# The second product of a chunked MLP in rounded parts, and a routing stage in another order

**Profile.** How to read it: one execution, slowest core, us unless ns; L and a number is a source line. 1 busy time by engine, 2 the same in 40 slices (tenths; PEclk the granted TensorE clock), 3 DMA queues, 4 the chain that set the end, 5 groups by cost and what they waited for, 6 DMA issues and landing times.

```text
span 2250.9 us, 27337 instructions
## 1 busy us (share of the span) xinstructions
PE 2044.6 (91%) x11199; PEld 1657.8 (74%) x11199; DVE 1340.7 (60%) x1791; ACT 836.6 (37%) x1050; POOL 262.0 (12%) x210
## 2 busy tenths in 40 slices
PE   4999899999999869999789999999999994999991
PEld 2687555699998658888547765648999984888881
DVE  2486345444454568888668843553354454888893
ACT  2225521200011247888432454121001212778771
POOL 2142010200000210000112401010000000001002
PEclk8999999999999869999889999999999995999996
DMA  9224710312314479999632244021312324899984
GB/s 348 81 113 171 268 42 1 113 38 75 128 42 168 171 298 406 410 412 403 261 136 79 104 199 151 10 75 38 113 38 94 124 85 159 334 412 408 417 331 159
DMA packets 95151, 417.17 MB, mean 185 GB/s; under 512 B 7545, under 2 KB 9641, under 8 KB 64177
## 3 DMA queue, kind: packets, MB, share of 16 engines
q1 hardware_dynamic: 71376, 331.89, 38.2%
q0 software_dynamic: 18864, 65.62, 7.8%
q10 hardware_dynamic: 4784, 17.87, 2.0%
HBM read 378.85 MB, written 36.50 MB: 185 GB/s over the span
## 4 chain that ended last, share of the span: by engine, by line
PE 85%; DVE 8%; ACT 3%; DMA 2%; issue 2%; POOL 0%; SPq 0%; DVEq 0%; POOLq 0%; ACTq 0%
PE ps L718 75%; PE ps L863 2%; PE ps L730 2%; PE ps L1176 1%; DMA work<-in_x_sample_dram 1%; ACT work L1441 1%; PE ps L1187 1%; DVE work L1781 1%; DVE k_low L1801 1%; DVE q_stacked L1796 1%; PE ps L928 1%; DVE work L1787 0%; DMA ring_lo<-y_dram,slots_u 0%; PE ps L773 0%; PE ps L1093 0%
## 5 line engine op out<-in xcount | busy, mean ns | idle before, releaser
L2177 DVE TENSOR_TENSOR expert_low<-ring_lo,expert_high 128x2048 fp32r<-128x2048 f32 x172 | 386.3, 2286 | 3.6 <-ACT expert_high L1576 3.6
L1576 ACT ACTIVATE expert_high<-ring_lo 128x2048 fp32r<-128x2048 f32 x172 | 326.3, 1914 | 108.9 <-PE ps L718 92.9
L718 PE MATMUL ps<-ring_lo,hT 128*128 128x512 f32 (+1 forms) x800 | 323.0, 560 | 14.0 <-ACT work L1487 5.4
L718 PEld LDWEIGHTS ps<-ring_lo,hT 128*128 128x128 f32 x800 | 151.4, 193 | 162.1 <-issue 157.2
L718 PE MATMUL ps<-expert_high,x_high 128*128 128x512 f32 x512 | 207.8, 406 | 9.2 <-DVE expert_low L2177 9.2
L718 PE MATMUL ps<-expert_high,x_low 128*128 128x512 f32 x512 | 202.6, 396 | 0.0
L718 PE MATMUL ps<-expert_low,x_high 128*128 128x512 f32 x512 | 201.2, 393 | 0.0
L1514 ACT ACTIVATE work<-ps 128x640 f32<-128x640 f32 x48 | 33.9, 706 | 441.6 <-PE ps L718 441.6
L718 PE MATMUL ps<-h_hi,w_hi 128*128 128x320 f32 x768 | 175.1, 309 | 2.7 <-POOL h_lo L2335 2.7
L718 PE MATMUL ps<-h_hi,slot_rounded 128*128 128x320 f32 x768 | 175.1, 309 | 0.0
L718 PE MATMUL ps<-h_lo,w_hi 128*128 128x320 f32 x768 | 174.9, 309 | 0.0
(11 more groups left out here) (303 smaller groups left out, 3700.3 us busy)
## 6 DMA issues: line engine op xcount, KB each, us to landing
ring_lo<-in_w_up_dram SPq DMA_DIRECT2D x64, 1024.0 KB, 8.0
ring_lo<-in_w_gate_dram SPq DMA_DIRECT2D x54, 1024.0 KB, 7.9
ring_lo<-in_w_down_dram SPq DMA_DIRECT2D x54, 1024.0 KB, 8.2
ring_lo<-in_w_in_dram SPq DMA_DIRECT2D x26, 2048.0 KB, 8.0
ring_lo<-in_w_mod_dram SPq DMA_DIRECT2D x24, 2048.0 KB, 12.5
y_dram<-branch ACTq DMA_DIRECT2D x32, 512.0 KB, 8.2
work<-in_w_down_dram SPq DMA_DIRECT2D x10, 1024.0 KB, 8.2
work<-in_w_gate_dram SPq DMA_DIRECT2D x10, 1024.0 KB, 8.2
```

What stands on the lines that cost most here:

```text
L718: return pe.matmul(out, lhsT, rhs, start=(k == 0), stop=(k == n - 1))
L1576: A(e_high[n % HIGH], e_raw[n % RAW], ACT.Copy).then_inc(ec_a.sem, 1)
L2177: TT(out=e_low[n % RAW], in0=e_raw[n % RAW], in1=e_high[n % HIGH].bitcast(F32), op=ALU.subtract).then_inc(el_v.sem, 1)
```

**Starting point.**

- time, median of 3 runs: 2254.87 us (2249.12 to 2256.53)
- profiled execution, its own time: 2252.73 us
- its span in the trace: 2250.9 us
- granted TensorE clock, mean: 0.952
- busy: TensorE matmul / weight load: 2044.6 us (91%) / 1657.8 us (74%)
- busy: VectorE / ScalarE / GpSimd: 1340.7 us (60%) / 836.6 us (37%) / 262.0 us (12%)
- chain that ended last: TensorE 85%, VectorE 8%, ScalarE 3%, DMA 2%

**Reference program.**

```python
def chunk_mlp(u, v, w_s, b_s, g_norm):
    B, S, _ = u.shape
    vn = rms_norm(v, g_norm).reshape(B, S // BLOCK, BLOCK, N_MLP_GROUPS, MLP_GC)
    f = jnp.einsum('gij,bnjgc->bnigc', w_s, vn) + b_s.T[None, None, :, :, None]
    return u * f.reshape(B, S, MLP_W).astype(u.dtype)

# trunk_layer: h (640 x 1024) times the columns mu and mv of w_in (512 each), then
cm = chunk_mlp(jax.nn.gelu(mu), jax.nn.gelu(mv), lw['w_spatial'], lw['b_spatial'], lw['mlp_norm'])

def route(h, w_router, b_router):
    scores = jax.nn.sigmoid(jnp.einsum('td,de->te', h, w_router))
    sel = (scores + b_router).reshape(T, N_EXPERT_GROUPS, EXPERTS_PER_GROUP)
    g_idx = jnp.argmax(jnp.sum(lax.top_k(sel, TOP_K)[0], axis=-1), axis=-1)
    in_group = jnp.take_along_axis(sel, g_idx[:, None, None], axis=1)[:, 0]
    _, loc = lax.top_k(in_group, TOP_K)
    eid = g_idx[:, None] * EXPERTS_PER_GROUP + loc
    ...
# moe_ffn: tokens sorted by expert into blocks of 128 (a token's rank in its expert gives its slot),
# each block through silu(x w_gate) * (x w_up), times w_down, then gathered back per token
```

**Change tried.** Four things change. (1) The mu product is computed from high and low parts, as 24 fp32r matmuls a tile in place of 8 f32 ones; ScalarE writes the high part of mu's weights into the slot that gr has left, GpSimd writes the low part over mu, and GpSimd's low parts of h are computed behind the mv products. (2) The ranks of all five tiles are accumulated in one row of PSUM by 7 matmuls in place of 20, and the first modulation group of the next layer is split around them, six of its eight steps ahead. (3) VectorE handles both choices of experts in one chain of double width, and takes the turned h2 of the former tile ahead of the norm of the present one. (4) Ahead of the first expert, VectorE computes the low parts of the first expert weights ahead of the low part of the gathered rows.

```diff
@@ last_read: who frees a slot
-                 "vr": (z_p, 5 * NT), "gr": (gr_p, NT), "mv": (m_p, NT), "mu": (m_p, 2 * NT),
+                 "vr": (z_p, 5 * NT), "gr": (m_p, 2 * NT), "mv": (m_p, NT), "mu": (m_p, 2 * NT),
@@ TensorE
+                def mu_product(tt):
+                    w(pe, m_a, l, NT + tt - 3)
+                    w(pe, zl_g, l, 4)
+                    w(pe, hh_v, l, 1)
+                    w(pe, hl_g, l, tt + 1)
+                    w_high, w_low = slot_r[slot_of[l, "gr"]], slot_r[slot_of[l, "mu"]]
+                    for k in range(KD):
+                        ks = slice(k * 512, (k + 1) * 512)
+                        for m, (hk, wk) in enumerate(((hi3, w_high), (hi3, w_low), (lo3, w_high))):
+                            i = mm(bank((NT + tt) % 4), hk[:, k, tok(tt)], wk[:, ks], 3 * k + m, 3 * KD)
+                    i.then_inc(m_p.sem, 1)
...
-                    mlp_product(1, "mu", tt)
+                    mu_product(tt)
...
-                    mod_group(l + 1, 0, 4)
+                    mod_group(l + 1, 0, 4, 0, 6)
                 w(pe, oh_v, l, 1)
-                for tt in range(NT):
-                    out = ps[:, 1, tt * NE:(tt + 1) * NE]
-                    for t2 in range(tt):
-                        mm(out, ones, r_oh[:, t2, :], t2, tt + 1)
-                    mm(out, before, r_oh[:, tt, :], tt, tt + 1)
-                for tt in range(NT):
-                    i = mm(ps[:, 1, 80:96], ones, r_oh[:, tt, :], tt, NT)
+                pe.matmul(ps[:, 1, 0:NT * NE], before, flat(r_oh), start=True, stop=False)
+                pe.matmul(ps[:, 1, NT * NE:(NT + 1) * NE], ones, r_oh[:, 0, :], start=False, stop=False)
+                for tt in range(NT):
+                    t1 = NT if tt == 0 else NT + 1
+                    i = pe.matmul(ps[:, 1, (tt + 1) * NE:t1 * NE], ones,
+                                  r_oh[:, tt, :].unsqueeze(1).broadcast_to([P, t1 - tt - 1, NE]),
+                                  start=False, stop=(tt == NT - 1))
                 i.then_inc(rk_p2.sem, 1)
+                if l + 1 < LAYERS:
+                    mod_group(l + 1, 0, 4, 6, KD)
@@ ScalarE, in the retention loop
+                    if tt == 2:
+                        act.wait_ge(full[slot_of[l, "mu"]], full_at((l, "mu")))
+                        A(slot_r[slot_of[l, "gr"]], slot[slot_of[l, "mu"]], ACT.Copy).then_inc(gr_a.sem, 1)
@@ VectorE
                 for tt in range(NT):
                     residual(1, tt)
-                    if tt == PROMPT:
+                    if tt >= 1:
+                        take_h2(tt - 1)
+                    norm_mid(tt)
+                    if tt == 2:
                         w(V, mod2p_in, l, 32)
                         gain_of(1)
-                    norm_mid(tt)
-                    if tt >= 1:
-                        take_h2(tt - 1)
...
-                for n in range(2):
-                    oh = (r_oh0, r_oh1)[n]
-                    dot(r_rank[n], ps[:, 1, 0:80].rearrange("p (t e) -> p t e", e=NE), oh)
-                    dot(r_ob, tiles_of(r_ex), oh)
-                    ... 12 steps for one choice, on 128 x 5 numbers and 128 x 140 for block_oh
+                step.do(TT(out=r_tmp2..., in0=ps[:, 1, 0:80]..., in1=r_ohs..., op=ALU.mult))
+                step.do(V.tensor_reduce(r_ranks, r_tmp2.rearrange("p (c e) -> p c e", e=NE), AX.X, ALU.add))
+                ... the same steps once, on 128 x 10 numbers and 128 x 280 for block_oh
                 for n in range(2):
                     TT(out=slot_oh[n], ..., op=ALU.is_equal).then_inc(tab_v.sem, 1)
...
-                rows_low(0)
                 for n in range(HIGH - 1):
                     low(n)
+                rows_low(0)
@@ GpSimd
+                w(G, gr_a, l, NT + 1)
+                for part in range(4):
+                    cs = slice(part * D, (part + 1) * D)
+                    i = G.tensor_tensor(out=slot_r[slot_of[l, "mu"]][:, cs], in0=slot[slot_of[l, "mu"]][:, cs],
+                                        in1=slot_r[slot_of[l, "gr"]][:, cs].bitcast(F32), op=ALU.subtract)
+                i.then_inc(zl_g.sem, 1)
                 w(G, hh_v, l, 1)
                 for tt in range(NT):
-                    w(G, m_p, l, NT + tt + 1)
+                    w(G, m_p, l, tt + 1)
                     low, high = ... tile tt of h_lo, h_hi
                     G.tensor_tensor(out=low, in0=h3[:, :, tok(tt)], in1=high.bitcast(F32), op=ALU.subtract
                                     ).then_inc(hl_g.sem, 1)
```

More of the change, by code:

```diff
@@ L310, in trunk @@
         zh_v = signal("z_high_parts", 3)
-        zl_g = signal("z_low_parts", 3)
+        zl_g = signal("z_and_mu_low_parts", 4)
         hr_g = signal("h_joined", 2 * NT)
@@ L341, in trunk @@
         gr_p = signal("gr_product", NT)
-        gr_a = signal("gr_silu", NT)
+        gr_a = signal("gr_silu_and_mu_high", NT + 1)
         o_p = signal("ret_out", NT)
@@ L613, in trunk @@
         slot_oh = [w_(8192 + NT * P * n, NT * P).rearrange("p (t s) -> p t s", t=NT) for n in range(2)]
+        block_ohs = w_(9472, 2 * NT * NTAB)
         block_oh = [w_(9472 + NT * NTAB * n, NT * NTAB).rearrange("p (t b) -> p t b", t=NT) for n in range(2)]
@@ L647, in trunk @@
         r_ei = take(branch, NT * 8).bitcast(U32).rearrange("p (t e) -> p t e", t=NT)
+        r_ohs, r_tmp2 = branch[:, 8 * T + 3 * NT * NE:8 * T + 5 * NT * NE], branch[:, 8 * T + 6 * NT * NE:8 * T + 8 * NT * NE]
         r_gf = take(branch, NT)
-        r_ef = [take(branch, NT) for _ in range(2)]
+        r_efs = take(branch, 2 * NT)
+        r_ef = [r_efs[:, NT * n:NT * n + NT] for n in range(2)]
         r_w = [take(branch, NT) for _ in range(2)]
         r_wn = [take(branch, NT) for _ in range(2)]
-        r_rank = [take(branch, NT) for _ in range(2)]
-        r_dest = [take(branch, NT) for _ in range(2)]
-        r_hi, r_ob, r_sum, r_fl = (take(branch, NT) for _ in range(4))
+        r_ranks, r_dests, r_hi, r_ob, r_fl = (take(branch, 2 * NT) for _ in range(5))
+        r_sum = take(branch, NT)
         r_cnt, r_ov, r_c0, r_c1, r_ex = (take(branch, NE) for _ in range(5))
@@ L657, in trunk @@
         r_eo = take(branch, OVER)
-        r_mod = [take(branch, NT) for _ in range(2)]
+        r_mods = take(branch, 2 * NT)
+        r_mod = [r_mods[:, NT * n:NT * n + NT] for n in range(2)]
         assert at[0] <= 6528, at[0]
@@ L718, in mm, with mod_group @@
                 return pe.matmul(out, lhsT, rhs, start=(k == 0), stop=(k == n - 1))
-            def mod_group(l, g, b):
-                pe.wait_ge(bias_in[min(g, 1)], (16 if g == 0 else 32) * (l + 1))
-                for k in range(KD):
+            def mod_group(l, g, b, k0=0, k1=KD):
+                for k in range(k0, k1):
                     key = ("mod", l, 4 * g + k // 2)
@@ L733, in mod_group @@
                         i.then_inc(mod_pc, 1)
+                if k1 < KD:
+                    return
+                pe.wait_ge(bias_in[min(g, 1)], (16 if g == 0 else 32) * (l + 1))
                 bias = mod_area(l, g)[0]
@@ L979, in mlp_product @@
                     i.then_inc(m_p.sem, 1)
+                hi3 = h_hi.rearrange("p (k t) -> p k t", k=KD)
+                lo3 = h_lo.rearrange("p (k t) -> p k t", k=KD)
+                def mu_product(tt):
[9 more added lines that the diff above has]
+                    i.then_inc(m_p.sem, 1)
                 state_product(0)
@@ L1042, in _ @@
                 w(pe, m_a, l, 2 * NT)
[L1043 to L1046, removed]
                 for br in range(3):
@@ new lines, in _ @@
+                step.do(TT(out=r_tmp2.rearrange("p (n t e) -> p n t e", n=2, t=NT),
+                           in0=ps[:, 1, 0:80].rearrange("p (t e) -> p t e", e=NE).unsqueeze(1).broadcast_to([P, 2, NT, NE]),
+                           in1=r_ohs.rearrange("p (n t e) -> p n t e", n=2, t=NT), op=ALU.mult))
+                step.do(V.tensor_reduce(r_ranks, r_tmp2.rearrange("p (c e) -> p c e", e=NE), AX.X, ALU.add))
+                step.do(TT(out=r_tmp2.rearrange("p (c e) -> p c e", e=NE), in0=r_ex.unsqueeze(1).broadcast_to([P, 2 * NT, NE]),
+                           in1=r_ohs.rearrange("p (c e) -> p c e", e=NE), op=ALU.mult))
@@ new lines, in _ @@
+                step.mark(V.tensor_reduce(r_ob, r_tmp2.rearrange("p (c e) -> p c e", e=NE), AX.X, ALU.add))
+                step.mark(TS(out=r_hi, in0=r_ranks, scalar1=float(P), scalar2=None, op0=ALU.is_ge))
+                step.do(TS(out=r_fl, in0=r_ranks, scalar1=float(P), scalar2=None, op0=ALU.is_ge))
+                for m in range(1, NT - 1):
+                    step.do(STT(out=r_fl, in0=r_ranks, scalar=full_blocks[:, m:m + 1], in1=r_fl, op0=ALU.is_ge,
+                                op1=ALU.add))
@@ new lines, in _ @@
+                step.mark(STT(out=r_mods, in0=r_fl, scalar=-float(P), in1=r_ranks, op0=ALU.mult, op1=ALU.add))
+                step.do(TT(out=r_ob, in0=r_ob, in1=r_efs, op=ALU.subtract))
+                step.do(TT(out=r_hi, in0=r_hi, in1=r_ob, op=ALU.mult))
```

(13 more changed lines are left out.)

**Outcome.** Faster: a run takes 1.8% less time than it did.

The changed kernel takes 2213.48 us (median of 4 runs, 2211.86 to 2214.94) against 2254.3 us before: a ratio of 0.9822 with a 95% interval of 0.981 to 0.9835. The profiled execution has a span of 2210.0 us, 40.9 us less than before.

The account below looks back on a forecast made before the run. The prediction took a chain of single waits, nearly all on the path that sets the end, as the bound. Gains of 14.5 + 4 + 11.5 + 2.4 + 4.4 = 37 us gave 2218 us, range 2207 to 2233.

Parts of the forecast that it names:

- MLP in rounded parts: Chunked MLP: mu products about 5.5 us each instead of 6.87, h_lo wait of 2.36 us gone; 9.1 us a layer.
- gate weights would come late: MLP: gate weights loaded behind mu's high part in gr's slot come 20 us a layer late; 2258 us, slower 0.02.
- VectorE 2 us late for the first MLP tile: First MLP tile: VectorE comes about 2 us after TensorE wants it, leaving 7 to 7.5 us a layer, 14.5 for two.
- The turned h2 taken ahead of the last norm: Routing: the last logits but one start about 2 us earlier, 4 us in two layers.
- Ranks of tokens by 7 matmuls in place of 20: Routing: rank products need about 3 us instead of 7.34 and 8.73; gains taken as 6 and 5.5 us.
- VectorE's chains for the two choices joined: Routing: joining saves perhaps 2.7 us, but TensorE's first table products become exposed; net 1.2 us a layer, 2.4 in all.
- Weight rests off the path: Between x_low and first expert: the weight rest of 2.21 us leaves each layer's path; 4.4 us in all.
- the step that called the gather's time free: Ahead of the first expert: the weight rest is done during the gather, with no cost counted for it.
- late expert weights: Expert halves behind the later last modulation piece come 20 us a layer late, losing the gain; 2258 us, slower 0.02.

**Why the forecast of 2218 us came near, and which of its steps failed.**

The main cause of the 40.8 us is that a serial path was shortened in both layers at places where nothing else ran underneath. The two traces give 16.5 us to the chunked MLP with mu's product in rounded parts, 12.6 us to the ranks of tokens with the modulation group split around them, 7.4 us to taking h2 ahead of the norm, 4.3 us to the weight rests (the low parts of the expert weights, which VectorE computes) ahead of the low part of the gathered rows, and 3.5 us to VectorE's joined chain for both choices of experts; a longer gather takes 6.9 us of that back. With the MLP alone put back the kernel took 2234.9 us, with the ranks alone by 20 matmuls 2223.2 us, with the order of h2 and norm alone put back 2220.2 us, against 2213.5 us with all of the change. So the forecast of 37 us met 37.4 us in the stretches it spoke of, but that is luck: its terms were too low by 2.0, 3.4, 1.1 and 1.1 us, and the gather of 6.9 us took that back.

- **MLP in rounded parts, 5.5 us a product and no wait for h_lo (GpSimd's low part of h): right.** The product takes 5.46 us in place of 6.87, and the wait of 2.36 us is gone. The forecast feared that gate weights would come late, as mu's high part holds the slot they wait for until the mu products are done. They did not: the 1680 records behind the first gate product take 245.99 us before and after.
- **VectorE 2 us late for the first MLP tile, taken off in each layer: wrong.** TensorE waited about 0.1 us for it. One reason is TensorE itself. Its last mv product takes 8.80 us before and after, and not the 6.87 us of the later products, at a mean granted clock of 0.81, after TensorE had waited 2.7 us for the first GELU; so it came to the first MLP tile only at 409.48 us. That the forecast reckoned this product at 6.87 us would explain its 2 us, but it doesn't spell the sum out. The other reason is branch_low, the long VectorE step ahead of that tile, which became shorter. Timelines of GpSimd and VectorE, before and then after:

```profile
403.64 2.53 POOL L2335 TENSOR_TENSOR h_lo<-hT,h_hi 128x1024 fp32r<-128x1024 f32 x1 [82.91 <-PE ps L718]
403.99 4.85 DVE L1935 TENSOR_TENSOR branch_low<-branch,branch_high 128x2560 fp32r<-128x2560 f32 x1
```

```profile
385.37 10.15 POOL L2368 TENSOR_TENSOR h_lo<-hT,h_hi 128x1024 fp32r<-128x1024 f32 x4 [25.82 <-DVE h_hi L1937]
390.61 2.71 DVE L1988 CUSTOM_DVE_ANT_0 work<-work 128x512 f32<-128x512 f32 x1
...
396.11 0.69 DVE L1988 CUSTOM_DVE_ANT_0 work<-work 128x512 f32<-128x512 f32 x1
...
397.50 2.25 DVE L1988 CUSTOM_DVE_ANT_0 work<-work 128x512 f32<-128x512 f32 x1 [0.69 <-ACT work L1510]
...
405.44 2.83 DVE L1958 TENSOR_TENSOR branch_low<-branch,branch_high 128x2560 fp32r<-128x2560 f32 x1
```

GpSimd's steps for h_lo now run earlier, beside VectorE's sums of squares, and no longer beside branch_low. Of the five sums four took 2.25 to 2.75 us in place of 0.69. The first four fell into time that VectorE had free; the fifth, which nothing hid, put the start of branch_low back by about 1.4 us, and branch_low itself became 2.02 us shorter, so VectorE came to the tile at 408.18 us. With the whole MLP put back, h_lo with it, the sums took 0.69 us and branch_low 4.85 us again. That run puts mu's products back too, so that the overlap itself is what lengthens them is read from the timelines.

- **The turned h2 taken ahead of the last norm, 2 us a layer: right in kind, too small.** It gave 3.99 and 3.45 us. The fourth tile's logits start 3.06 and 3.05 us earlier and not 2. What comes on top, and the forecast left out, is that they run at a higher mean clock: 2.63 and 3.17 us in place of 3.56 and 3.57. That part changes from run to run, with 2.32 to 3.54 us for the same logits in the kernels that keep this order. With only the order put back, both layers returned to 16.45 us from the last residual to the sigmoid.
- **Ranks of tokens by 7 matmuls in place of 20, and the next layer's modulation group split around them, 11.5 us: right, 12.6.** The ranks take 2.40 and 3.19 us in place of 7.34 and 8.73. With 20 matmuls again and the group still split, the first layer lost 3.8 and the second 5.6 us; with the group whole and 7 matmuls, the first layer lost 1.35 us. That leaves about 1.85 of the first layer's 7.0 us. No run puts both back at once, but the traces have 1.60 us of it in the 20 matmuls themselves: behind the whole group they took 7.34 us at a granted clock of 0.60, and with the group split 5.74 us at 0.79.
- **VectorE's chains for the two choices joined, 2.4 us: right in kind, 3.5, both of its terms too small.** The forecast set 2.7 us saved on VectorE against table products of TensorE that come to lie bare, 1.2 us net a layer. In the second layer VectorE's part fell from 12.13 to 8.20 us, 3.9 us, and TensorE's products behind it rose from 2.35 to 4.48 us, 2.1 us.
- **Weight rests off the path, done during the gather of the rows, 4.4 us: 4.3 us between rows and expert, but the step that called the gather's time free was wrong.** In the second layer the rests ran beside GpSimd's two indirect issues and stretched them from 1.02 and 0.98 us to 3.05 and 1.85; with the rests alone put back behind the rows the issues and the gather fell back (6.37 to 4.48 us), so the new order of the rests is worth only 0.26 us there, and 2.2 us in the first layer.
- **Left out: the first layer's gather, 4.12 to 9.05 us.** The forecast feared late expert weights; what happened is that the gather was late because of them. Seven halves of expert matrices, 1 MB each, are asked for once the last modulation pieces are read, and the faster routing issues its gather 10.3 us after that request (775.75 to 786.06) where 23.8 us lay between before. During the gather, 3.1 MB of weights moved beside its rows. With the fifth and later halves held until the first gather had landed, it took 4.25 us and the kernel 2207.5 us.

The Trainium skill, "SBUF — State Buffer", section "Who interferes with whom", says that a VectorE instruction with two inputs in SBUF contends with a GpSimd instruction that reads SBUF, and that the second to start is blocked until the first is done. The traces agree: the stretched VectorE sums of 2.71 us are about as long as one of GpSimd's h_lo steps beside them (10.15 us for four), and the indirect issue of 3.05 us began 0.14 us after the first of three rests of 2.2 us each, so it ended about 1.0 us after that rest, the time that an issue takes alone.

What stays open: why the same instructions in the output projection and in the last expert product take 32.9 or 34.5 us and 5.7 to 8.6 us in one execution or another, and what sets the clock of the fourth tile's logits. Neither was followed up, and the first is about as large as the smaller terms here; with one trace each, a term below some 2 us is known from its own stretch only and not from the total.

**What to carry to other kernels.**

Where one engine hands to the next, put what the next one waits for ahead of what nobody waits for; the gain is the wait, and at times the next engine's higher clock after a shorter idle as well (up to 1.2 us here, and nearly nothing in one case). A small gather that everything waits for should be issued ahead of bulk loads that have slack, and every shortening in front of it has to be checked against the loads it now meets. Work moved into a "free" wait is free only if the engine it shares a path with is idle too: look at the other engine's own durations, before and after.

**What the runs showed of the hardware.**

- Weight loads in flight doubled the time of a gather of 128 rows, from 4.25 to 9.00 us, though the gather was on another queue: 3.1 MB of weights moved in these 9 us, and the DMA engines moved 417 GB/s in all, against 125 GB/s for the gather alone.
- VectorE's weight rests stretched GpSimd's issue of an indirect DMA from 1.02 to 3.05 us, with no byte of another queue moving in the second layer.
- TensorE's granted clock was 0.50 for the fourth tile's logits after 4.09 us of idle, 3.56 us for their 16 records. After 1.03 us of idle it was between 0.51 and 0.81 in the mean in different runs and layers, 3.54 to 2.32 us for the same records.
